# Prompt attention: scores of two heads per pass in TensorE's row halves, no zero-padded queries, a ring of four score buffers, and the sample search spread over more steps

## The edit

The score matmuls take queries and keys straight from `qT` and `kT` on 64 rows, and the steps are reordered so that neighbours use the lower and the upper 64 rows; both of a pair are issued together, chunk by chunk. The zero-padded buffer, its memset and the ScalarE copies are gone. The probability buffer has four slots; scores of tiles 0 to 3 rotate over four PSUM banks, those of tiles 4 to 7 over two pairs of banks. Maximum and exponential run two steps ahead, and ScalarE reads out the transposes before the next exponential. VectorE's 32 bits lie in steps 2 to 42 and the two marks in steps 43 and 44; ScalarE's 16 high bits in steps 2 to 26 and the 16 low ones in 31 to 57; the sample keys are narrowed in step 29 and marked in step 61.

```diff
@@ -1516,7 +1516,9 @@
     scale = float(HD) ** -0.5
-    steps = [(i, h) for i in range(TILES) for h in range(HEADS)]
+    steps = [(i, 4 * m + 2 * half + which) for i in range(TILES) for m in range(2) for which in range(2)
+             for half in range(2)]
+    RING = 4
...
@@ -1527,25 +1529,31 @@
-        sm = sb("sm", [P, 2, SEQ])
+        sm = sb("sm", [P, RING, SEQ])
         pT = sb("pT", [P, 2, TILES, P])
-        qz = sb("qz_att", [P, 2, 2, 2, 2, P])
         mx, nmx = sb("mx", [P, HEADS * TILES]), sb("nmx", [P, HEADS * TILES])
...
         pt_ps, pt_read, o_ps, inv_made, o_read = (sem(n) for n in ("pt_ps", "pt_read", "o_ps", "inv_made", "o_read"))
-        q_put = sem("q_put_att")
         keys = {"hi": sb("hi_s", [NS, KEYS], U16), "lo": sb("lo_s", [NS, KEYS], U16)}
...
-        @block.gpsimd
-        def _(pool):
-            nc.gpsimd.memset(qz[:], 0.0).then_inc(q_put, 1)
+        def wide(n):
+            return steps[n][0] >= 4
+        def score_banks(n):
+            first = 2 * (n % 2) if wide(n) else n % 4
+            return psum[:, first:first + 1 + wide(n), :].rearrange("p a b -> p (a b)")
+        def spread(first, last, count):
+            at = [first + j * (last - first + 1) // count for j in range(count)]
+            return lambda n: [j for j in range(count) if at[j] == n]
+        late_bits, high_bits, low_bits = spread(2, 42, 32), spread(2, 26, 16), spread(31, 57, 16)
...
@@ -1559,17 +1567,17 @@
                 i, h = steps[n]
-                w = (i + 1) * P
+                w, col = (i + 1) * P, i * HEADS + h
                 dve.wait_ge(s_ps, n + 1)
-                if n >= 2:
-                    dve.wait_ge(pt_ps, first_part[n - 1])
-                bank = 2 * (n % 2)
+                if n >= RING:
+                    dve.wait_ge(pt_ps, first_part[n - RING + 1])
                 nc.vector.tensor_tensor_reduce(
-                    sm[:, n % 2, 0:w], psum[:, bank:bank + 2, :].rearrange("p a b -> p (a b)")[:, 0:w],
+                    sm[:, n % RING, 0:w], score_banks(n)[:, 0:w],
                     x["pbias"][:, score_off(i):score_off(i) + w], scale, -3e38, ALU.add, ALU.max,
-                    mx[:, n:n + 1]).then_inc(sm_made, 1)
+                    mx[:, col:col + 1]).then_inc(sm_made, 1)
                 dve.wait_ge(sm_made, n + 1)
-                nc.vector.tensor_scalar(nmx[:, n:n + 1], mx[:, n:n + 1], -1.0, None, ALU.mult).then_inc(max_made, 1)
+                nc.vector.tensor_scalar(nmx[:, col:col + 1], mx[:, col:col + 1], -1.0, None, ALU.mult
+                                        ).then_inc(max_made, 1)
...
@@ -1587,18 +1595,16 @@
                                 (NS, x["ssc"][:], 0, KEYS, x["sbias"][:]))
-            FIRST = len(LATE)
-            MARK = FIRST + 32
-            S_NARROW, S_MARK = 20, MARK + len(LATE) + 4
+            MARK, S_NARROW, S_MARK = 43, 29, 61
             def search(n):
-                if n < FIRST:
+                if n < len(LATE):
                     late.prepare(n)
-                elif n < FIRST + 32:
-                    late.bit(n - FIRST)
-                    if n - FIRST == 15:
+                for at in late_bits(n):
+                    late.bit(at)
+                    if at == 15:
                         late.narrow()
-                elif MARK <= n < MARK + len(LATE):
+                if MARK <= n < MARK + len(LATE):
                     late.mark(n - MARK)
...
@@ -1608,59 +1614,56 @@
             largest(0)
+            largest(1)
             for n in range(len(steps)):
-                if n + 1 < len(steps):
-                    largest(n + 1)
+                if n + 2 < len(steps):
+                    largest(n + 2)
                 search(n)
-                if n % HEADS == 1 and n > HEADS:
+                if n % HEADS == 2 and n > HEADS:
                     finish(n // HEADS - 1)
...
             def exps(n):
-                w = (steps[n][0] + 1) * P
+                i, h = steps[n]
+                w, col = (i + 1) * P, i * HEADS + h
                 act.wait_ge(max_made, n + 1)
-                nc.scalar.activation(sm[:, n % 2, 0:w], sm[:, n % 2, 0:w], ACT.Exp, bias=nmx[:, n:n + 1],
-                                     accum_out=rsum[:, n:n + 1]).then_inc(p_made, 1)
-            def put_queries(i):
-                if i >= 2:
-                    act.wait_ge(s_ps, (i - 1) * HEADS)
-                for half in range(2):
-                    rows = slice(64 * half, 64 * half + 64)
-                    nc.scalar.copy(qz[rows, i % 2, :, half],
-                                   t["qT"][rows, :, i * P:(i + 1) * P].rearrange("p (m a) q -> p m a q", m=2)
-                                   ).then_inc(q_put, 1)
-            act.wait_ge(q_put, 1)
-            put_queries(0)
-            put_queries(1)
+                nc.scalar.activation(sm[:, n % RING, 0:w], sm[:, n % RING, 0:w], ACT.Exp, bias=nmx[:, col:col + 1],
+                                     accum_out=rsum[:, col:col + 1]).then_inc(p_made, 1)
             exps(0)
+            exps(1)
             for n in range(len(steps)):
-                if n + 1 < len(steps):
-                    exps(n + 1)
-                if n % HEADS == 0 and HEADS <= n < (TILES - 1) * HEADS:
-                    put_queries(n // HEADS + 1)
                 for g in range(first_part[n], first_part[n + 1]):
                     read_part(act, g)
-                b = n - 2 if n < 18 else n - 6 if n >= 22 else -1
-                if 0 <= b < 32:
-                    sign_bit(nc, act, keys, keys["lo" if b >= 16 else "hi"][:], junk_s[:], b)
+                if n + 2 < len(steps):
+                    exps(n + 2)
+                for at in high_bits(n):
+                    sign_bit(nc, act, keys, keys["hi"][:], junk_s[:], at)
+                for at in low_bits(n):
+                    sign_bit(nc, act, keys, keys["lo"][:], junk_s[:], 16 + at)
...
             def scores(n):
-                i, h = steps[n]
-                m, half, which = h // 4, h // 2 % 2, h % 2
-                pe.wait_ge(q_put, 1 + 2 * (i + 1))
-                if n >= 2:
-                    pe.wait_ge(sm_made, n - 1)
+                pair = (n, n + 1)
+                if wide(n):
+                    pe.wait_ge(sm_made, n)
+                elif n >= 4:
+                    pe.wait_ge(sm_made, n - 2)
+                i = steps[n][0]
                 for c in range(0, (i + 1) * P, 512):
                     w = min(512, (i + 1) * P - c)
-                    mm = pe.matmul(psum[:, 2 * (n % 2) + c // 512, 0:w], qz[:, i % 2, m, half, which],
-                                   t["kT"][:, m, c:c + w], start=True, stop=True)
-                mm.then_inc(s_ps, 1)
+                    for u in pair:
+                        h = steps[u][1]
+                        m, rows = h // 4, slice(64 * (h // 2 % 2), 64 * (h // 2 % 2) + 64)
+                        mm = pe.matmul(score_banks(u)[:, c:c + w],
+                                       t["qT"][rows, 2 * m + h % 2, i * P:(i + 1) * P],
+                                       t["kT"][rows, m, c:c + w], start=True, stop=True)
+                        if c + w == (i + 1) * P:
+                            mm.then_inc(s_ps, 1)
...
@@ -1670,7 +1673,7 @@
                         mm = pe.transpose(psum[:, 4 + g % 2, (c - c0) * P:(c - c0 + 1) * P],
-                                          sm[:, n % 2, c * P:(c + 1) * P], cst["ident"][:])
+                                          sm[:, n % RING, c * P:(c + 1) * P], cst["ident"][:])
                     mm.then_inc(pt_ps, 1)
...
@@ -1685,8 +1688,8 @@
             for n in range(len(steps)):
-                if n + 1 < len(steps):
-                    scores(n + 1)
+                if n % 2 == 0 and n + 2 < len(steps):
+                    scores(n + 2)
                 transposes(n)
...
```

## The program it belongs to

```python
D_ATT, HEAD_DIM, N_HEADS, N_KV_HEADS, Q_BLOCK = 512, 64, 8, 4, 128   # 8 blocks of 128 queries
def _attend_selected(q, k_sel, v_sel, valid):
    qg = q.reshape(b, t, N_KV_HEADS, Q_PER_KV, HEAD_DIM)
    s = jnp.einsum('btngd,btknd->btngk', qg, k_sel) * HEAD_DIM ** -0.5
    s = jnp.where(valid[:, :, None, None, :], s, -jnp.inf)
    pr = jax.nn.softmax(s, axis=-1)
    return jnp.einsum('btngk,btknd->btngd', pr, v_sel).reshape(b, t, D_ATT)
def block(i):                        # queries i*128 .. i*128+127
    sc = _index_scores(qib, wib, ki) # causal
    _, idx = lax.top_k(sc, 256)      # the 256 best keys of each query
    return _attend_selected(qb, k[bidx, idx], v[bidx, idx], idx <= tpos[None, :, None])
```

## The kernel as it stood

| | |
|---|---|
| time, median of 3 | 2532.73 us (2532.58 to 2535.27) |
| the profiled execution: its time, its span | 2534.43 us, 2532.7 us |
| mean granted TensorE clock | 0.888 |
| phase's first instruction (GpSimd memset of the query buffer) | 720.47 us |
| first score matmul | 723.63 us |
| VectorE's last result of the phase (L1580) | begins 1010.39 us, 0.69 us long |
| VectorE's mark of the sample keys (step 40, L1460 to L1423) | 902.96 to 918.22 us |
| next transfer after the phase | 1011.34 us |

### Profiler output for the unedited kernel

The page is one execution under the profiler, slowest core; times in us unless marked ns, Lnnn a source line. Parts: engine busy times, 40 slices in busy tenths (PEclk is TensorE's granted clock), DMA queues, the critical chain, the costliest instruction groups (busy, mean ns, idle before and its releaser), DMA issues. The chain is left out here.

```text
span 2532.7 us, 30261 instructions
## 1 busy us (share of the span) xinstructions
PE 2092.5 (83%) x9272; PEld 1130.5 (45%) x9273; DVE 957.6 (38%) x2105; ACT 639.3 (25%) x1343; POOL 371.9 (15%) x533
## 2 busy tenths in 40 slices
PE   4799943887747679795899896999999999999975
PEld 1566743552124457453577563333333433333322
DVE  6100046759979953332644563111111111111116
ACT  2100001235557844223312110111111111111114
POOL 0000030010000000100043200222222222222210
PEclk8899975887755889897899897999999999999987
DMA  9500020010000000655025126797979979898867
GB/s 368 229 1 0 1 53 0 5 32 25 17 0 1 1 1 1 266 201 217 25 93 205 56 94 280 231 329 235 332 238 330 343 233 347 283 350 296 299 195 282
DMA packets 86644, 411.35 MB, mean 162 GB/s; under 512 B 20409, under 2 KB 25273, under 8 KB 57242
## 3 DMA queue, kind: packets, MB, share of 16 engines
q1 hardware_dynamic: 59474, 296.24, 30.4%
q0 software_dynamic: 25856, 109.60, 15.8%
q10 hardware_dynamic: 1232, 4.46, 0.5%
HBM read 355.41 MB, written 63.95 MB: 166 GB/s over the span
## 5 line engine op out<-in xcount | busy, mean ns | idle before, releaser
L3030 PE MATMUL psum<-wx,hT_x 128*64 128x512 f32 x2208 | 499.4, 605 | 39.1 <-DMA wx<-in_w_e 27.4
L3030 PEld LDWEIGHTS psum<-wx,hT_x 128*64 128x64 f32 x2208 | 184.8, 139 | 353.1 <-issue 353.1
L2956 DVE COPY hT_x<-psum 128x512 f32<-128x512 f32 x69 | 47.7, 691 | 563.5 <-PE psum L3017 563.5
L3072 PE MATMUL psum<-wx,hidT_x 128*64 128x512 f32 x1104 | 252.1, 598 | 1.3 <-ACT hidT_x L2973 1.3
L2973 ACT COPY hidT_x<-psum 128x256 f32<-128x256 f32 x69 | 25.7, 372 | 498.7 <-PE psum L3056 498.7
L2327 PE MATMUL psum<-wx 128*128 128x512 f32 (+1 forms) x288 | 130.8, 614 | 1.4 <-PEq L2005 1.4
L3072 PEld LDWEIGHTS psum<-wx,hidT_x 128*64 128x64 f32 x1104 | 73.1, 136 | 128.0 <-issue 118.2
L3007 DVE TENSOR_SCALAR y_x<-psum,slot_gate 128x512 f32<-128x512 f32 x69 | 51.8, 751 | 194.9 <-PE psum L3072 189.3
L1672 PE MATMUL psum<-ident,sm 128*128 128x128 f32 x288 | 53.0, 318 | 75.8 <-ACT sm L1624 49.4
L2946 POOL DMA_INDIRECT scr_acc<-y_x,add_idx x69 | 110.6, 1602 | 32.2 <-issue 32.2
L1661 PE MATMUL psum<-kT,qz_att 128*128 128x512 f32 (+3 forms) x192 | 96.0, 619 | 12.3 <-ACT qz_att L1632 12.3
(11 more groups left out here) (691 smaller groups left out, 3233.3 us busy)
## 6 DMA issues: line engine op xcount, KB each, us to landing
wx<-in_w_e SPq DMA_DIRECT2D x201, 1024.0 KB, 9.8
wa<-in_w_ada SPq DMA_DIRECT2D x8, 3072.0 KB, 13.0
xt<-in_x_prompt SPq DMA_DIRECT2D x16, 512.0 KB, 4.9
f<-scr_acc SPq DMA_DIRECT2D x16, 512.0 KB, 10.9
scr_acc<-zero SPq DMA_DIRECT2D x11, 512.0 KB, 16.0
w<-in_w_in SPq DMA_DIRECT2D x1, 5392.0 KB
wx<-in_w_out SPq DMA_DIRECT2D x2, 2048.0 KB, 12.2
scr_x<-x POOLq DMA_DIRECT2D x8, 512.0 KB, 3.0
```

What stands on the lines that cost most here:

```text
L3030: mm = pe.matmul(psum[at, 2 + par, :].rearrange("p (j f) -> p j f", j=2), hT[:, par, k, at], w13[:, :, k], start=(k == 0), stop=(k == KD - 1))
L3072: mm = pe.matmul(psum[at, 5 + c, :], hidT[:, k, at], w2[:, k, c * 512:(c + 1) * 512], start=(k == 0), stop=(k == 1))
```

## Timing with the edit

New time over old: 0.9859, so faster.

The changed kernel takes 2497.3 us (median of four, 2491.65 to 2504.49) against 2534.0 us (median of four, 2532.58 to 2535.4): ratio 0.9859, 95% interval 0.9843 to 0.9874, which is 1.41% or 36 us. The profiled execution of it is its fastest, 2491.65 us with a span of 2489.9 us; single executions of the changed kernels differ by some 10 us, so that profiles show where time lies and ratios how much it is.

The account below looks back on a forecast made before the run. VectorE was to bound the phase until about 870 us, TensorE from about 925. An earlier start, marks ending near 898, 70 us of steps and the sample's mark gave 973 instead of 1011: 2493 us, range 2474 to 2514.

Parts of the forecast that it names:

- Overlap first, cheaper scores second: Whole phase: most gain from VectorE and TensorE no longer waiting in turns, less from cheaper score matmuls; not sized separately.
- The head: Start of the phase: without the memset and query copies it starts 3 us sooner.
- VectorE's work up to the second of its two marks: Phase start through step 44: about 168 us of work, 177 with waits, ending near 898 us.
- The last 19 steps: Steps after the marks of step 44: 3.5 to 3.8 us each, 70 us together, ending at 968 us.
- The mark of the samples' keys: Step 61, 15 us long: outlasts TensorE's tail by about 5 us, ending the phase near 973 us.
- Phase: The whole edited phase: ends near 973 us instead of 1011, 38 to 40 us less.
- Steps of tiles 4 to 6: Tiles 4 to 6: 3.3 to 3.8 us a step, bound by ScalarE.
- Tile 7: Widest tile: about 3.4 us a step instead of 4.38, 7 to 8 us less if nothing else binds.
- what happens if row halves do not overlap: Score matmuls of the two row halves not running together: about 7 us of the gain go.
- the strongest way to the other side: Wide tiles: TensorE granted 0.50, steps double to 5 to 7 us, some 60 us more, about 2550 us.

## Review

### Why the prediction was right, and where one step was not

The forecast was 2493 us in a range of 2474 to 2514; the measured time is 2497.3 us, 36 us less than before where about 40 were forecast.

**The main cause.** Before the change VectorE and TensorE took turns waiting: each had about 205 us of work in a phase of 291 us. The change lets them overlap. Three parts of it were taken back one at a time: with the old search schedule the kernel took 2512.5 us (ratio 0.9915, so the schedule is worth 14 us on top of the rest), with two probability buffers and one step of lookahead 2509.5 us (0.9911, 13 us), and with the scores over zero-padded full rows 2505.0 us (0.9895, 9 us). That these add up to the whole gain of 36 us is partly chance, since each was measured with the other two in place. Put in from the other end, the search schedule alone made the kernel before 8 us faster (0.9967), row halves with the new score banks and the pairwise issue 14 us more (0.9911), and the buffers with the second step of lookahead the last 13. "Overlap first, cheaper scores second" holds both ways, 27 against 9 or 21 against 14. The score banks and the pairwise issue were not tried alone.

**Buffers carry the overlap; the second step of lookahead shows only at the end.** With one step ahead instead of two, and four buffers kept, tiles 0 to 6 took as long as in the changed kernel (209.5 against 210.3 us in the profiles); with two buffers as well they took 7.3 us more, and VectorE waited 46.7 us for transposes to release a buffer. The buffer lets VectorE write a step's scores while the transposes of two steps before still read theirs. At the end, with one step ahead, a 15 us mark stands in front of the last maximum, and tile 7 took 50.4 us instead of 39.9. The medians show less of that than the profile (2500.7 us, ratio 0.9862 against 0.9859), so what lookahead is worth between nothing and some 10 us stays open; buffers and lookahead together are the 13 us.

**The sum's terms.** The head was put at 3 us and measured 3.2 (first instruction to first maximum: 3.99, now 0.80). VectorE's work up to the second of its two marks (the writing of the selected keys, in step 44) was put at 168 us, or 177 with waits; it was 163.8 and 174.0, from 716.4 to 890.4 us. The last 19 steps were put at 70 us and took 70.4, to TensorE's last result at 960.8. The mark of the samples' keys, moved to step 61, was to outlast TensorE by 5 and did by 6.6. Phase: 38 us forecast, 39.7 in the profiled execution.

**That the 70 us came out is in part luck.** Steps of tiles 4 to 6 were put at 3.3 to 3.8 us, bound by ScalarE, and the last 19 at 3.5 to 3.8. From 891.5 to 934.0 us ten steps took 4.3 us each, and the last eight, to 960.8 us, some 3.3. Tile 7, which was to gain 7 to 8 us if nothing else bound, took 39.9 us where it had taken 38.8: two steps with scores took 7.07 us (3.5 each instead of 4.38) with TensorE busy 25.00 and ScalarE 24.61 of 25 us, so that both bound, and the samples' mark ended the phase 6.6 us behind TensorE. With the search put back out of tiles 6 and 7 they took 25.0 and 34.1 us. The windows of the changed kernel show what held tile 6:

```profile
880.00:888.00 8.00, 0.65 (x6) 0.51 (x5) 7.76 (x13) 4.47 (x8) 0.00 (x0) 0.80 0.00 1
888.00:896.00 8.00, 4.55 (x19) 2.45 (x19) 4.57 (x9) 1.47 (x3) 0.00 (x0) 0.56 0.00 0
896.00:904.00 8.00, 6.92 (x55) 5.66 (x53) 3.82 (x10) 7.90 (x14) 0.00 (x0) 1.00 0.00 0
904.00:912.00 8.00, 6.58 (x27) 5.47 (x29) 0.00 (x0) 7.15 (x14) 0.00 (x0) 0.58 0.01 2
```

```profile
882.10 0.94 ACT L1632 ACTIVATE sm<-sm,nmx 128x768 f32<-128x768 f32 x1 [3.73 <-DVE nmx L1579]
...
891.45 3.36 PE L1662 MATMUL psum<-kT,qT 64*128 64x512 f32 x8 [10.80 <-DVE mx L1574]
...
905.41 1.73 PE L1675 MATMUL psum<-ident,sm 128*128 128x128 f32 x7 [2.32 <-ACT pT L1563]
```

Both marks stand next to each other on VectorE, 17 us long, and TensorE sits idle for 10.8 us. It waits for the maximum of step 47, which frees the score banks of the next pair; the transposes of step 46, whose exponential was done at 883.0 us, stand behind that pair in TensorE's list. The granted clock is 0.56 in the stretch behind the gap, 1.00 in the next, and 0.58 in the one from 904 us. A set of eight score matmuls took 3.36 us instead of 1.77 in the first and in the last of these. The second fall came with 2.3 us of idle time, from 903.1 to 905.4 us; whether that was its reason no run here settles. The Trainium skill, "TensorE: Matmul & The Clock Gate", Part 1, "What's actually happening", says that the clock follows how busy the engine has been lately and that idleness throttles it; the fall behind the 10.8 us gap agrees.

**The step that failed: what happens if row halves do not overlap.** That was put at 7 us of loss. With both heads of each pair in the same half, so that the 64-row matmuls ran one after another, the kernel took 2586 us, 89 us over the changed one and slower than before the change. The loss was priced by the number of matmuls alone. The granted clock stayed at 0.50 from 720 to 1040 us, with TensorE busy 38 to 40 of every 40 us from 800 us on, and every matmul there, the full-row ones too, ran at 1.2 GHz: eight transposes took 1.97 us instead of 1.07. Some 12 us after the last 64-row matmul, which ended at 1038.5 us, the clock rose, and at 1052 us eight transposes took 1.04 us. The same serial count over 128 zero-padded rows was granted 1.00 in the wide tiles and took 2505 us. So the outcome that the prediction named as the strongest way to the other side, a clock of 0.50 in the wide tiles at some 60 us, does exist in this phase (tiles 5 to 7 took 74 us more than in the changed kernel), but not for the reason given: it was to come from gaps between the pairs, and it came with hardly a gap, from 64-row matmuls that ran alone. What kept it off was that the two halves run together. The Trainium skill, "TensorE: Matmul & The Clock Gate", Part 1, "What's actually happening", has the clock set by how busy the engine has been; read as the profile's busy time, that would give this kernel full speed, and the measured 0.50 says no.

**Part of the row halves' saving came back as a slower clock.** Against the same kernel with zero-padded scores, row halves cut the score matmuls from 84.1 to 54.8 us busy, but transposes and value matmuls rose from 127.7 to 143.7 us. The granted clock was 0.59 with row halves and 0.75 with padded scores from 760 to 800 us, and 0.87 and 1.00 from 840 to 880 us; over the whole program it was 0.884 to 0.893 in four executions and 0.893 to 0.899 in four with padded scores. That the pairs themselves lower the clock is only argued from this. In tiles 0 to 4 VectorE set the pace, so neither mattered there.

### What to carry to other kernels

When two engines each have two thirds of a phase's work and wait in turns, look for the buffer whose release the waiting engine needs before making any operation cheaper; here deeper buffering and an even spread of the side work gave 21 to 27 of 36 us, by the order in which the parts are counted. Take zero padding out of a contraction only if something else fills the freed rows at the same time: 64-row matmuls in concurrent pairs gained 9 us, one at a time they lost 81 against the padded ones. Side work that takes longer than the buffered lead of the other engines (two adjacent marks of 8 us here) stalls them, and slow clock can follow the stall; splitting or separating it is the next thing to try, which no run here did.

### What the runs showed of the hardware

- Matmuls of 64 rows in the two row halves, issued in turn, run together: eight of 512 columns in 1.99 us, against 1.94 for four over 128 rows. The Trainium skill, "TensorE: Matmul & The Clock Gate", Part 3, has the same for narrower row groups, and in "Why this matters for your kernels" that the gain is concurrency, a small single matmul taking as long as a full one. The traces agree: at 1.2 GHz four lone 64-row matmuls of 384 columns took 2.92 us, and two over 128 rows 1.59.
- Lone 64-row matmuls between full-row ones held the granted clock at 0.50 from 720 to 1040 us, with TensorE busy 295 of the 320. With the same matmuls padded to 128 rows it was 1.00 from 840 to 880 us. With the lone ones the clock rose some 12 us after the last of them, with full-row matmuls alone on the engine.
- After a set of paired 64-row matmuls no weight load of the transposes came before the set had all but ended (at 941.05 us, the set ending at 941.12), after 0.76 us of idle time of the loader. Behind 128-row ones the first came 0.59 us before their end, after 0.24 us ("issue" in both). The Trainium skill, "TensorEngine Tiling (Array Packing)", "Key Properties", says that a change of tiling mode drains the engine; that fits, though no run here isolates it.
